# Moved weight splits, pair selections, gate evacuations and a small softmax in a two-stage transformer kernel

### What is the reference?

```python
def first_block(...):
    for i in range(DEPTH):
        ...
        o_a = rmsnorm(windowed_gqa_sink(qa, ka, va, rel_bias_table, sink_a[i]), g_out_a[i])
        o_b = rmsnorm(dilated_mixture(qb, kb, vb, rel_bias_table), g_out_b[i])
        ...
        gate = jax.nn.sigmoid(jnp.einsum('bsd,de->bse', h, w_ple_gate[i]) + b_ple_gate[i])
        ple = jnp.einsum('bsk,kd->bsd', p[i], w_ple_proj[i])
        h = h + rmsnorm(gate * ple, g_post_ple[i])
    return h

def second_block(...):
    ...
    p_lb = jax.nn.softmax(hgrn_lb_logits.astype(jnp.float32), axis=0)
    lower_bounds = jnp.cumsum(p_lb, axis=0) - p_lb[0:1]
    for l in range(DEPTH_2):
        h = rms_norm(x, norm1_g[l])
        u = h @ w_in[l]
        ...
        y_a = conv_module(u_conv, ...)          # 31 taps, 512 channels
        y_b = mla(...)
        y_c = hgrn2(hq, hf, hi, hg, lower_bounds[l], hgrn_norm_g[l], w_hgrn_out[l])
        gates = jax.nn.sigmoid(u_gate).reshape(B, L, N_BRANCH, D)
        mix = gates[:, :, 0] * y_a + gates[:, :, 1] * y_b + gates[:, :, 2] * y_c
        x = x + mix @ w_out[l]
        ...

def hgrn2(q, f_raw, i, g, lb, norm_g, w_proj):
    k = (1.0 - lb) * jax.nn.sigmoid(-f_raw)
    ...
```

### What does the change do?

Six things are moved; the arithmetic stays the same.

- In the first block's attention, ScalarE splits the next weight chunk right after it has taken the queries, keys or values of a unit out of PSUM (inside `query_leads`, `key_leads`, or `evacuate`), where before the split stood behind the first copy of the next phase's exponentials, or behind the copy of the values.
- The copy of the sinks on VectorE stands in front of the last maximum, where before it stood behind the last biased score.
- The wait for the zeroed accumulator stands in front of the feed-forward loop, where before it stood in every group.
- The lower bounds' softmax (`lb_max` to `oml`) is computed in each of the two layers, in front of the convolution, where before it was computed once for both layers at the end of the first block. Its exponential on ScalarE, and a load of the Sigmoid table behind it, move along. The sum of squares at the end of the first block is signalled after the eighth product, where before it was signalled after the seventh square.
- In the convolution VectorE takes gate values 2 and 3 at taps 7 and 15, where before it took them at taps 5 and 12.
- In the recurrence the selections of levels 0 and 1 stand at the start of every head, behind its first fill steps, where before those of the second to fourth head stood near the end of the head before; and all of VectorE's last fill steps of a head are taken at its end.

```diff
@@ -309,8 +309,7 @@
         mlaw = [mlaw0, work2[:, 6:8, :].rearrange("p k t -> p (k t)")[:, 0:6 * P]]
-        lb_max, lb_sum = (few(4) for _ in range(2))
-        oml_of = few(2, 4)
+        lb_max, lb_sum, oml = (few(4) for _ in range(3))
         lb_e = few(2, 4)
@@ -1234,6 +1233,7 @@
                 act.drain().then_inc(qk_lead, 1)
+                split_weights()
 
@@ -1246,11 +1246,10 @@
                 act.drain().then_inc(qk_lead, 1)
+                split_weights()
 
             key_leads(ka2)
-            split_weights()
             query_leads(qa2)
-            split_weights()
 
@@ -1274,11 +1273,9 @@
 
-            def phase(hd, behind, split):
+            def phase(hd, behind):
 
                 copy_exps(hd, 0)
-                if split:
-                    split_weights()
                 for b in range(QB):
@@ -1299,19 +1296,17 @@
                     copy_values(vb)
-                    if following:
-                        split_weights()
 
...
 
-                for b in phase(0, lambda: evacuate(vbT, T0, ready=value_ready), True):
+                for b in phase(0, lambda: evacuate(vbT, T0, ready=value_ready, split=True)):
                     exp_block(1, b)
...
                         load_biases(0, (t + 1, t + 5))
-                for b in phase(1, new_queries, True):
+                for b in phase(1, new_queries):
                     exp_block(2, b)
-                for b in phase(2, (lambda: query_leads(qb2)) if following else nothing, False):
+                for b in phase(2, (lambda: query_leads(qb2)) if following else nothing):
                     exp_block(3, b)
@@ -1319,7 +1314,7 @@
                         output_squares(b, 0, 512, ss8[:, b:b + 1])
-                for b in phase(3, (lambda: key_leads(kb2)) if following else nothing, following):
+                for b in phase(3, (lambda: key_leads(kb2)) if following else nothing):
                     if following:
@@ -1395,10 +1389,6 @@
                     act.drain().then_inc(ple_kept, 1)
-            act.wait_ge(consts2_in, 16 * 5)
-            act.wait_ge(lb_max_ready, n.next(lb_max_ready))
-            act.activation(lb_e, lb_e, ACT.Exp).then_inc(lb_exp_ready, 1)
-            act.preload_act_table(ACT.Sigmoid)
             for m in range(KD):
@@ -1408,6 +1398,7 @@
             split_weights()
+            act.wait_ge(consts2_in, 16 * 5)
             for k in range(KD):
@@ -1437,8 +1428,10 @@
                     split_input(HID, T2, whole_ready, k)
-                    if k == 5:
-                        used_up()
+                used_up()
+                act.wait_ge(lb_max_ready, n.next(lb_max_ready))
+                act.activation(lb_e, lb_e, ACT.Exp).then_inc(lb_exp_ready, 1)
+                act.preload_act_table(ACT.Sigmoid)
 
@@ -1836,7 +1829,6 @@
                         hidden(*take(), m, tok)
-                    dve.wait_ge(m_zero, 1)
                     for m in range(KD):
@@ -1922,19 +1914,18 @@
                 i = hd % 2
+                if banded:
+                    dve.tensor_copy(ss[:, i, :, 0], sinks[:, bass.ds(t + 4 * half, 1)].to_broadcast([P, QB]))
                 maximum(hd, QB - 1)
...
 
-            def score_block(hd, b, t):
+            def score_block(hd, b):
                 if hd is None:
...
                 biased_score(hd, b)
-                banded, half = HEADS[hd]
-                if b == QB - 1 and banded:
-                    dve.tensor_copy(ss[:, hd % 2, :, 0], sinks[:, bass.ds(t + 4 * half, 1)].to_broadcast([P, QB]))
                 if b > 0:
@@ -1965,7 +1956,7 @@
                         behind()
-                    score_block(scored, b, scored_t)
+                    score_block(scored, b)
                     if b == 0 and late is not None:
@@ -2006,7 +1997,7 @@
                 for b in range(QB):
-                    score_block(hd, b, 0)
+                    score_block(hd, b)
                 if hd == 0:
@@ -2045,43 +2036,23 @@
             feed_forward_root(T1)
+            dve.wait_ge(m_zero, 1)
             feed_forward(M, T1, FF_PER, m_ready, lambda m: sum_but_last(U, T1, m))
...
             rest_of_input(H, Ul1, T1, KD - 1)
-            dve.wait_ge(consts2_in, 16 * 5)
-            dve.tensor_copy(pairm[:, :], pairf)
-            lb01 = v2all[:, 0, V2["lb0"]:V2["lb0"] + 8].rearrange("p (l h) -> p l h", l=2)
...
-            for layer in range(LAYERS):
-                dve.tensor_scalar(oml_of[:, layer, :], oml_of[:, layer, :], -1.0, 1.0, ALU.mult, ALU.add)
-            dve.drain()
             pass_units(KD)
...
                 dve.drain().then_inc(m_ready, 1)
-                sum_but_last(HID, T1, m)
+                if m < KD - 1:
+                    add_square(HID, T1, m)
+            dve.drain().then_inc(sum_ready, 1)
+            dve.wait_ge(consts2_in, 16 * 5)
             for k in normalized("g_post_ple", T1):
@@ -2131,9 +2102,10 @@
 
+            dve.tensor_copy(pairm[:, :], pairf)
+            dve.drain()
             for layer in range(LAYERS):
                 kept = kept_tokens(layer)
-                oml = oml_of[:, layer, :]
                 dve.tensor_copy(v2[:, :], v2all[:, bass.ds(layer, 1), :].rearrange("p o c -> p (o c)"))
@@ -2170,6 +2142,25 @@
 
+                lb01 = v2[:, V2["lb0"]:V2["lb0"] + 8].rearrange("p (l h) -> p l h", l=2)
+                dve.tensor_tensor(lb_max, lb01[:, 0, :], lb01[:, 1, :], ALU.max)
+                dve.drain()
+                dve.tensor_tensor(lb_e, lb01, lb_max.unsqueeze(1).to_broadcast([P, 2, 4]), ALU.subtract)
+                dve.drain().then_inc(lb_max_ready, 1)
+                dve.wait_ge(lb_exp_ready, n.next(lb_exp_ready))
+                dve.tensor_tensor(lb_sum, lb_e[:, 0, :], lb_e[:, 1, :], ALU.add)
+                dve.drain()
+                dve.reciprocal(lb_sum, lb_sum)
+                dve.drain()
+                dve.tensor_tensor(lb_e, lb_e, lb_sum.unsqueeze(1).to_broadcast([P, 2, 4]), ALU.mult)
+                dve.drain()
+                dve.scalar_tensor_tensor(oml, lb_e[:, 1, :], col2("second"), lb_e[:, 0, :], ALU.mult, ALU.add)
+                dve.drain()
+                dve.tensor_tensor(oml, oml, lb_e[:, 0, :], ALU.subtract)
+                dve.drain()
+                dve.tensor_scalar(oml, oml, -1.0, 1.0, ALU.mult, ALU.add)
+
+                dve.drain()
                 def gate_values(t):
@@ -2180,8 +2171,8 @@
                             dve.wait_ge(hc_padded, n.next(hc_padded))
-                        if pair == 0 and k in (5, 12):
-                            gate_values(2 if k == 5 else 3)
+                        if pair == 0 and k in (7, 15):
+                            gate_values(2 if k == 7 else 3)
                         for t in (2 * pair, 2 * pair + 1):
@@ -2275,9 +2266,8 @@
                     fill(FILL_LEVEL)
-                    if h == 0:
-                        select_pairs(0)
-                        select_pairs(1)
+                    select_pairs(0)
+                    select_pairs(1)
                     for level in range(3, LEVELS + 1):
@@ -2310,7 +2300,6 @@
                     fill(FILL_KEYS + FILL_UPDATE + FILL_OUTPUT)
-                    fill(FILL_PAIRS + FILL_SUMS)
                     if following:
@@ -2323,10 +2312,6 @@
                             less(zal[:, t, :], za[:, t, :], zah[:, t, :].bitcast(F32)).then_inc(za_ready, 1)
-                    if following:
-                        select_pairs(0)
-                        select_pairs(1)
-                    fill(FILL_SPREAD)
                     dve.wait_ge(spread_done, n.next(spread_done))
@@ -2337,7 +2322,7 @@
                     dve.drain()
-                    fill(FILL_LAST)
+                    fill(FILL_PAIRS + FILL_SUMS + FILL_SPREAD + FILL_LAST)
 
```

More of the change, by code:

```diff
@@ L2053, in _ @@
             rest_of_input(H, Ul1, T1, KD - 1)
-            dve.wait_ge(consts2_in, 16 * 5)
-            dve.tensor_copy(pairm[:, :], pairf)
-            lb01 = v2all[:, 0, V2["lb0"]:V2["lb0"] + 8].rearrange("p (l h) -> p l h", l=2)
-            dve.tensor_tensor(lb_max, lb01[:, 0, :], lb01[:, 1, :], ALU.max)
-            dve.drain()
[L2059 to L2067, removed]
-            for layer in range(LAYERS):
[L2069 to L2075, removed]
-                dve.tensor_scalar(oml_of[:, layer, :], oml_of[:, layer, :], -1.0, 1.0, ALU.mult, ALU.add)
-            dve.drain()
             pass_units(KD)
```

### What did one profiled run look like?

One profiled execution on the slowest core, in us unless ns is written; L12 is line 12 of the kernel. 1 busy time (PEld: TensorE's weight loads), 2 busy tenths in 40 slices (PEclk: granted clock), 3 DMA queues, 4 the chain that ended last, 5 costly groups with the idle time before them and its releaser, 6 DMA issues.

```text
span 2806.8 us, 43746 instructions
## 1 busy us (share of the span) xinstructions
PE 2696.0 (96%) x16680; PEld 2364.3 (84%) x16680; DVE 1394.9 (50%) x2066; ACT 979.3 (35%) x1560; POOL 916.5 (33%) x396
## 2 busy tenths in 40 slices
PE   7998899999899999999999999999999999999998
PEld 5787688887699998888999999988987777788887
DVE  5665523324589685434352232597884343523222
ACT  4445423323433333433332232323224343333322
POOL 2211444444334121112444444343221113444444
PEclk9998999999899999989999999999999999999999
DMA  4120222222122111101222222222111012222223
GB/s 150 64 84 28 79 102 91 97 96 90 68 74 91 46 61 50 44 23 46 91 91 91 91 90 90 96 90 76 46 53 55 31 38 74 92 90 98 94 93 112
DMA packets 61792, 215.07 MB, mean 77 GB/s; under 512 B 8144, under 2 KB 8144, under 8 KB 61648
## 3 DMA queue, kind: packets, MB, share of 16 engines
q1 hardware_dynamic: 56192, 198.80, 20.2%
q10 hardware_dynamic: 5024, 12.82, 1.4%
q0 software_dynamic: 432, 1.43, 0.2%
HBM read 210.85 MB, written 2.16 MB: 76 GB/s over the span
## 4 chain that ended last, share of the span: by engine, by line
issue 64%; POOLq 33%; PE 1%; DVE 0%; POOL 0%; DVEq 0%; ACT 0%; ACTq 0%
POOLq L535 32%; POOLq L114 1%; PE ps L593 0%; PE ps L594 0%; PE ps L595 0%; DVE H L1722 0%; POOLq L533 0%; DVEq L1859 0%; POOL wl L534 0%; DVE M L1858 0%; POOL M L540 0%; PE ps L767 0%; POOL arena L545 0%; ACT L1408 0%; PE ps L633 0%
## 5 line engine op out<-in xcount | busy, mean ns | idle before, releaser
L534 POOL TENSOR_TENSOR wl<-stage,wh 128x1024 fp32r<-128x1024 f32 x374 | 907.5, 2427 | 1849.7 <-ACT wh L1125 1846.9
L593 PE MATMUL ps<-Uh,wh 128*128 128x264 f32 (+1 forms) x2640 | 895.6, 339 | 27.3 <-DVE Ul L1725 11.7
L594 PE MATMUL ps<-Ul,wh 128*128 128x264 f32 (+1 forms) x2640 | 864.4, 327 | 0.0
L595 PE MATMUL ps<-Uh,wl 128*128 128x264 f32 (+1 forms) x2640 | 862.6, 327 | 0.0
L1125 ACT ACTIVATE wh<-stage 128x1024 fp32r<-128x1024 f32 x374 | 396.6, 1060 | 1328.0 <-PE ps L595 1324.9
L593 PEld LDWEIGHTS ps<-Uh,wh 128*128 128x128 f32 x2640 | 503.8, 191 | 89.6 <-issue 12.8
L595 PEld LDWEIGHTS ps<-Uh,wl 128*128 128x128 f32 x2640 | 501.8, 190 | 42.7
L594 PEld LDWEIGHTS ps<-Ul,wh 128*128 128x128 f32 x2640 | 503.9, 191 | 40.2 <-issue 2.4
L594 PE MATMUL ps<-HIDl,wh 128*128 128x512 f32 (+1 forms) x1024 | 347.5, 339 | 0.0
L595 PE MATMUL ps<-HIDh,wl 128*128 128x512 f32 (+1 forms) x1024 | 346.3, 338 | 0.0
L593 PE MATMUL ps<-HIDh,wh 128*128 128x512 f32 (+1 forms) x1024 | 346.2, 338 | 0.0
(11 more groups left out here) (327 smaller groups left out, 3547.4 us busy)
## 6 DMA issues: line engine op xcount, KB each, us to landing
stage<-w SPq DMA_DIRECT2D x374, 512.0 KB, 3.4
arena<-bias_rows ACTq DMA_DIRECT2D x16, 448.0 KB, 5.1
arena<-w_mla ACTq DMA_DIRECT2D x8, 384.0 KB, 2.9
H<-xT SPq DMA_DIRECT2D x8, 256.0 KB, 6.4
out<-H ACTq DMA_DIRECT2D x8, 256.0 KB, 2.8
arena<-pT SPq DMA_DIRECT2D x1, 512.0 KB, 8.4
arena<-pairs POOLq DMA_DIRECT2D x1, 512.0 KB, 4.1
arena<-causal POOLq DMA_DIRECT2D x1, 320.0 KB, 3.1
```

The source lines that it names most:

```text
L534: pool.tensor_tensor(wl[:, j, :], stage[:, j, :], wh[:, j, :].bitcast(F32), ALU.subtract).then_inc(w_split, 1)
L593: pe.matmul(dst, w_lead, tok.part(a_lead, h), start=(k == 0), stop=False)
L594: pe.matmul(dst, w_lead, tok.part(a_rest, h), start=False, stop=False)
L595: mm = pe.matmul(dst, w_rest, tok.part(a_lead, h), start=False, stop=(k == len(acts) - 1))
```

### What were the times without the change?

| what | value |
| --- | --- |
| measured time, median of 3 (lowest to highest) | 2808.61 us (2807.94 to 2808.94) |
| the profiled execution: own time | 2808.61 us |
| the profiled execution: span of the core | 2806.8 us |
| TensorE matmul busy | 2696.0 us, 96% |
| VectorE busy | 1394.9 us, 50% |
| ScalarE busy | 979.3 us, 35% |
| GpSimd busy | 916.5 us, 33% |
| mean granted TensorE clock | 0.976 of full speed |

### What did the forecast say?

TensorE is busy 96% of the span, so moved work was to count only where TensorE waits or nearly waits for another engine. The terms 3 + 1 + 8 + 1 + 8 = 21 us gave 2829 us, range 2815 to 2843 us.

### Faster or slower?

Slower: a run takes 0.58% more time than it did.

The changed kernel takes 2833.48 us (median of 8 runs, 2822.89 to 2839.65) against 2813.69 us for the kernel before in the same measurement (2807.94 to 2823.39). The ratio is 1.0058, with a 95% interval of 1.0037 to 1.0079: slower by about 16 us. The two medians lie 20 us apart; the ratio goes with all 17 measured runs of the changed kernel (2821.65 to 2839.65 us), whose mean is 17 us above that of the kernel before. The profiled execution of the changed kernel took 2835.98 us, that of the kernel before 2808.61 us; 27 us lie between these two executions, more than between the kernels, and that gap is part of the story.

A forecast was written before the change was run, and what follows sets the result against it.

The forecast's parts named there:

- a weight split ahead of a copy in the attention: First block's attention: TensorE waits for copies that ScalarE now makes after a weight split; 4 us.
- a small softmax and later evacuations in the convolution's chain: Ahead of and in both layers' convolutions: softmax 8 us, later gate evacuations 1 us more; 9 us.
- two selections in the recurrence's chain of levels: Recurrence: two VectorE selections of 0.93 us each delay level operands for three heads and two layers; 11 us at most, 8 taken.
- the first two sources: The weight split in the attention (4 us) and the softmax with later evacuations in the convolution (9 us); 13 us.
- the third source: Recurrence: the two selections moved into the chain of levels; 8 us taken, 11 us at most.
- VectorE waited little in the old place: Recurrence: the selections leave a place with little VectorE waiting and cost up to 1.9 us for three heads and two layers.
- three copies of the values: Attention: the split now precedes ScalarE's copy of a head pair's values; about 1.05 us in each of three passes, 3 us.
- the exponentials behind the keys: Attention: the same split now precedes the first copy of exponentials behind the keys; 1 us more.
- The softmax in the convolution's chain: Ahead of both convolutions, whose ends TensorE waits for: the lower bounds' softmax adds 3.8 us twice, 8 us.
- The later gate evacuations: Convolution: later gate values hold a PSUM bank longer and stall units, mostly overlapping the wait at the end; 1 us more.

### Why was the prediction right in its size and wrong in its parts?

The forecast was slower, 2829 us and 21 us more, from three sources: a weight split ahead of a copy in the attention (4 us), a small softmax and later evacuations in the convolution's chain (9 us), and two selections in the recurrence's chain of levels (8 us). The kernel became slower by 0.58% (0.37 to 0.79%), 16 us, and took 2833.5 us. Direction and size held. Moved alone, two of the three sources cost too little to be measured; the third cost 10 us alone and 18 us in the whole, where 8 us were forecast. The sum came out right by luck: 13 us of it, for the first two sources, were not found in the time, and the third source had a second price, in clock, that the forecast did not have. With the third source alone undone, all the other moves together leave 1.0018 (1.0002 to 1.0035), about 5 us.

**The main cause is the place of the two selections of pairs in the recurrence.** The change copies the products of levels 0 and 1 at the start of a head's chain of levels, where before VectorE did it near the end of the head before. With only these selections put back where they stood, the changed kernel's ratio to the kernel before fell to 1.0021 (1.0001 to 1.0041), from 1.0058 (1.0037 to 1.0079) and, in a second measurement, 1.0079 (1.0061 to 1.0097). Moved alone, with the last fill steps of a head, they made the kernel before slower by 1.0035 (1.0020 to 1.0049). They cost in two ways, and the shift of the fill steps, which alone was not measured, may have a small share in both.

- *Directly.* Before, VectorE did the two selections (0.93 us each with the gap ahead of it) while it would otherwise wait for TensorE's spread of the inverses. Afterwards it idled 1.93 us there and did the selections at the head of the next chain, where TensorE then waited for them: 7 waits, 6.5 us in all, against one of 0.3 us. The forecast said that VectorE waited little in the old place and that the new one would cost up to 11 us, and took 8; the old place was a wait that the selections had filled, and the new waits measured 6 us. Moved alone, the part (selections and fill steps) added 4.6 us to TensorE's time without a matmul.
- *Through the clock.* In the profile of the kernel before TensorE is busy for 2696.0 us, in that of the changed kernel for 2712.6 us, with the same 16680 matmuls. The mean granted clock on one chip was 0.9735 for the kernel before (23 runs) and 0.9688 for the changed one (6 runs). If the missing share counts as lost time, that is (1 - 0.9688) x 2834 = 88 us against (1 - 0.9735) x 2812 = 75 us, an estimate of 14 of the 22 us between these means. With the selections and fill steps put back the mean clock was 0.9732, and TensorE's busy time in the profile 2696.9 us; with the selections alone put back the mean clock was 0.9725, beside 0.9727 for the kernel before in that measurement. The step of the forecast that failed here is that it priced the move in waits only: it had no term for the clock.

How a wait becomes clock is plainest in a wait that is *not* due to the selections. The second layer's first head in the changed kernel (us, then busy us of PE, PEld, DVE, ACT, POOL with counts, granted clock, DMA share, GB/s):

```profile
2000.00:2008.00 8.00, 7.92 (x67) 7.69 (x66) 7.21 (x9) 2.23 (x4) 2.73 (x2) 1.00 0.20 68
2008.00:2012.00 4.00, 0.00 (x0) 0.00 (x0) 3.77 (x5) 0.07 (x1) 2.31 (x1) 0.97 0.08 17
2012.00:2016.00 4.00, 3.47 (x15) 3.27 (x16) 3.46 (x8) 0.00 (x0) 0.00 (x0) 0.50 0.29 114
2016.00:2020.00 4.00, 4.00 (x19) 3.96 (x20) 1.73 (x5) 2.52 (x5) 0.00 (x0) 0.50 0.01 2
```

Four microseconds without a matmul, then the lower of the two levels, 1.2 GHz instead of 2.4: 0.21 us a matmul (4.00 us for 19) in place of 0.12 us (7.92 us for 67). The wait was 4.6 us, and between the weight splits that bound it this head took 48.5 us, against 39.3 us for the same head of the same layer in a second profile of this kernel, where the same wait fell into the first layer instead. The Trainium skill, "TensorE: Matmul & The Clock Gate", section "What's actually happening", says that the clock follows how busy TensorE has been lately; this trace agrees, with 0.50 behind a stretch of 0.00 busy us. A wait like it, of 4.6 or 4.7 us, is in four of the eleven profiles taken (of the kernel before, of the changed kernel twice, and of eight kernels with a part of the change), among them the one with only the attention's splits moved (which took as long as the kernel before) and the one with the selections put back. So these 9 us of the changed kernel's profile cannot be put down to the selections; which stalls make up the clock that the selections cost was not pinned down.

The same wait need not have the same effect. A wait of 2.7 us in the first layer's fourth head is in all eleven profiles. It left the clock at 1.00 in the six whose last fill steps stand where they stood in the kernel before, and was followed by 0.50 in the five where these are moved, the one with only the selections put back included. That drop goes with the fill steps; why, no run shows.

**The attention's split ahead of the copies was seen rightly, and half of it was given back.** The forecast gave 1.05 us for each of three copies of the values and 1 us for the exponentials behind the keys. With this part alone the two waits grew from 1.9 to 5.1 us and from 1.1 to 4.1 us, 6.2 us together, more than forecast. Yet the kernel took as long as before (1.0001, 0.9989 to 1.0014). Two other waits of the same stage, for copied exponentials on VectorE and for the keys' rests, shrank by 3.3 us together, and TensorE was without a matmul for 110.8 us in both profiles. The equality of the 110.8 us is partly chance, as that profile also holds one of the 4.7 us waits just named. About 3 us may be left (6.2 - 3.3), and the interval allows up to 4 us, but no more. (In the whole change, where the copy of the sinks is moved as well, the wait for exponentials copied by VectorE stayed at 3.3 us, against 3.5 us before; so there a little more of the price may stand.) The step that failed is the addition of single waits without asking which waits the same move relieves.

**The softmax in the convolution's chain had its price right, and the price was not paid in measurable time.** The forecast was 3.8 us a layer; in the changed kernel the chain takes 815.93 - 812.39 = 3.5 us:

```profile
812.39 1.54 DVE L2146 TENSOR_TENSOR small<-v 128x4 f32<-128x4 f32 x1
...
815.76 0.17 DVE L2161 TENSOR_SCALAR small<-small 128x4 f32<-128x4 f32 x1
```

Alone, it raised the wait at the end of the two convolutions from 5.0 to 9.1 us, 3.3 us in the first layer and 0.8 us in the second. But 12 runs took 0.9994 (0.9982 to 1.0007) of the kernel before. What offset it was not found. The step that failed is that 3.8 us more in the chain of a layer are 3.8 us more of time: in waits it was 4.1 us for both layers in place of 7.6, in time nothing measurable.

**The later gate evacuations cost nothing measurable beside the softmax.** The forecast said that most of their waits overlap the wait at the end of the convolution, and gave 1 us. Softmax and evacuations together ran at 1.0000 (0.9986 to 1.0015), with 5.1 us of waits for the gate values and 1.6 us at the end, where the softmax alone had 9.1 us at the end. Moved alone they made the kernel faster, 0.9972 (0.9958 to 0.9987), which was not forecast; TensorE's time without a matmul was 3.3 us smaller in that profile, and the rest no row explains.

**What stays open.** The four parts measured alone multiply to about 1.0002, and the whole is 1.0058. Most of that gap is the unexplained gain of the evacuations alone: with softmax and evacuations taken as they measured together (1.0000), the product is 1.0036, and its uncertainty (an estimate of 0.0025 from the three intervals) reaches into the whole's 1.0037 to 1.0079. The recurrence part cost 10 us alone and 18 us in the whole (2834.88 against 2816.81 us), and these intervals overlap too. So it is not shown that the moves cost more together than alone. If they do, a chance of where the clock falls is the reading that the profiles suggest; no run of its own tested it. Not tested either are the copy of the sinks and the wait for the zeroed accumulator alone; in the profiles the latter only traded a wait of 3.7 us for one of 4.0 us.

### What carries over to other kernels?

In a kernel whose TensorE is 96% busy, look for the places where the other engines idle *for* TensorE, and keep small independent work there; moved to the head of the next dependent chain, 1.9 us of VectorE work cost about 1 us of TensorE per round directly, and by the estimates above about as much again or more in clock. Before adding up new waits, ask which later waits the same move shortens, since a stage that is limited by one engine's chain only moves the place of its wait. Compare busy time at an equal count of matmuls: if it grew, look at the granted clock. And before a striking wait in a profile is put down to a change, look for it in profiles of kernels that do not have the change.

### What did the runs show of the hardware?

The granted clock differs between runs of one kernel, and its time with it: 35 runs of the kernel before on one chip went from 2803.29 us (mean clock 0.975) to 2824.02 us (0.970). So a profile of one run against one run (27 us here) overstates a difference of 16 us.

A VectorE instruction with two inputs in SBUF can be held until GpSimd's weight split ends. In the second layer's first head of the changed kernel four products took 4.89 us, while a split of 2.67 us began beside them:

```profile
2005.99 4.89 DVE L2293 SCALAR_TENSOR_TENSOR arena<-arena,v 128x528 f32<-128x528 f32 x4
...
2007.65 2.67 POOL L533 TENSOR_TENSOR wl<-stage,wh 128x1024 fp32r<-128x1024 f32 x1 [5.28 <-ACT wh L1124]
```

The eight of that line last 758 ns at the least, 760 ns in the median and 2842 ns at the most; in the kernel before, the longest of the eight was 770 ns. This hold stands directly ahead of the 4.6 us wait for the states and the fall of the clock. The two go together in all profiles: in the four with a wait of 4.6 or 4.7 us, the longest of these eight products is 2842 to 2846 ns, and in the seven others it is 770 to 772 ns. The Trainium skill, "SBUF — State Buffer", section "SBUF: two separate sides", calls the port pair of the two engines an exclusive lock that the later one waits for; the trace agrees, and also in the other direction: the convolution's 232 taps, with one input in SBUF and the other in PSUM, lasted 761 to 776 ns in the kernel before, beside the same splits. So it is the moment at which a split falls that decides which VectorE instruction meets it, and here that decided a wait of TensorE. Two profiles of the same changed kernel have the hold in different layers.
